# Retention's rotations of queries and keys moved from VectorE to GpSimd, one behind each conditioning load

## The chip, the cores and the metric

One core of a Trainium2 chip runs the whole program in one launch. The metric is the device time of that launch in microseconds. TensorE (PE) multiplies matrices, VectorE (DVE) and ScalarE (ACT) work elementwise and read or write PSUM, GpSimd (POOL) works elementwise on SBUF and issues part of the DMAs, SyncE (SP) issues the others. Each engine takes its instructions in the order in which they are written; semaphores order the engines among each other.

## The reference

One layer of a streaming encoder on 256 tokens of width 2048, all in float32, with the condition vector `c` setting a shift, a scale and a gate for each half of the layer:

```
mod  = silu(c) @ w_ada + b_ada                    # sh1 sc1 gt1 sh2 sc2 gt2, 2048 columns each
h    = modulate(rms_norm(x, g_mix), sh1, sc1)
proj = h @ w_in + b_in                            # rq rk rv rg (1024 each) | aq ak av
q, k = rotate_pairs(rq, cos, sin), rotate_pairs(rk, cos, sin) * RET_DIM ** -0.5
#  rotate_pairs: x1*c - x2*s, x1*s + x2*c on the even and odd columns of each head
ret  = silu(rg) * normed(retention(q, k, rv))     # 4 heads of 256, chunks of 64
att  = window_sink_attention(aq, ak, av, sinks)   # 16 heads of 64
x    = x + gt1 * ([ret, att] @ w_out)
x    = x + gt2 * conv_glu(modulate(rms_norm(x, g_ffn), sh2, sc2), ...)
out  = modulate(rms_norm(x, g_final), f_shift, f_scale)
```

The change is in the line of `rotate_pairs`.

## The kernel before

The matrix products are done in steps. A step is 1024 columns of 128 weight rows. SyncE loads it into `raw`; ScalarE writes its high half `whi` (L643), VectorE the low half `wlo = raw - whi` (L999, helper `lo`), and TensorE multiplies high and low halves in three passes (L1535 to L1537). `whi` and `wlo` have four places each, so ScalarE can make a step's high half only when TensorE has finished the step four before, and the low half follows the high half. All of this up to step 115 is written out by hand, step by step and engine by engine; the rest runs in loops.

The stretch of the change is written as positions `p` = step - 42. Retention's last queries and keys are made at p 2 to 9, its values (`rv`) at p 10 to 25, its gate (`rg`) from p 26 on. Window attention is interleaved: the scores of its first eight heads at p 2 to 5, those of the second eight at p 22 to 25 (L1800, `att_scores`). VectorE takes the scores out of PSUM, adds the mask and takes the maximum (L1199, `scores_out`); in its own order those of the second eight heads stand ahead of the low half of p 26. The second group of these scores (issued on TensorE behind p 23) waits until VectorE has taken out the first two.

The conditioning product `silu(c) @ w_ada` is cut into units of 128 x 1024 weights, 512 KB each. Part of the units go to TensorE in pairs (L1664). The others, numbered n here, go to VectorE, which multiplies each by a column of `c_act` and adds it to `acc` (L1009, helper `ada`): one unit behind each low half from p 0 on, two at p 24 and p 25, so that unit n = 16 is due at p 12, 17 at p 13, and so on up to 27 at p 23, then 28 and 29, 30 and 31. The units of both kinds are loaded by DMAs that GpSimd issues (L529). A unit of VectorE has one of four places in `ada_raw`, so GpSimd waits before unit n until VectorE has added unit n - 4. The loop on GpSimd that issues them also issues the pairs for TensorE where they are due:

```
for n in range(RING, 3 * KT):
    for pair in range(1, PAIRS):
        if UNITS[n - RING] < STEP_P0 + PAIR_AT[pair] <= UNITS[n - RING + 1]:
            pair_units(JOB_SH2, pair)
    dve_unit(n)
```

In the kernel before, GpSimd has nothing else to do in this stretch. The rotation is twelve operations of 128 x 1024 elements, six on the queries `qT` and six on the keys `kT`: four products with cosine or sine, one difference, one sum, all with both inputs and the output in SBUF (`rot_tmp` lies in `xb`). They stand on VectorE behind the unit of a position: two of the queries at p 10 and 11, four at p 14 to 17, the keys' six at p 18 to 23. The first reader of the rotated keys and queries is TensorE's `ret_scores(0)` behind p 27, and VectorE's `token_values` at p 28 waits for all twelve too, as it writes over `rot_tmp`.

At the very end of the kernel GpSimd has three elementwise operations of its own, products of 128 x 512 elements in SBUF (L630).

Of the kernel before, what the change touches and what calls it, by code (L numbers as in the profile page):

```python
# [25 lines left out]
ALU = mybir.AluOpType  # L26
ACT = mybir.ActivationFunctionType

P = 128
D, S, FF = 2048, 256, 5632  # L30
# [3 lines left out]
RH, RD = 4, 256  # L34
# [52 lines left out]
def build(nc, x, c, w_ada, b_ada, g_mix, w_in, b_in, sinks, w_out, g_ffn, w_up, w_conv, b_conv,  # L87
          w_down, w_final_ada, b_final_ada, g_final, rot, decay, masks, eye, out):
    ctx = ExitStack()
    with ctx:  # L90
# [3 lines left out]
        def sem(name):  # L94
            return ctx.enter_context(nc.semaphore(name))
# [30 lines left out]
        cs = arena[:, 2816:3328].rearrange("p (i s) -> p i s", s=S)  # L126
# [4 lines left out]
        qT = arena[:, 6400:8448].rearrange("p (h e s) -> p h e s", e=2, s=S)  # L131
        kT = arena[:, 8448:10496].rearrange("p (h e s) -> p h e s", e=2, s=S)
# [10 lines left out]
        rot_tmp = xb[:, 0, :].rearrange("p (i h s) -> p i h s", i=2, s=S)  # L143
# [20 lines left out]
        rot_in = sem("rot_in")  # L164
# [39 lines left out]
        spill = sem("spill")  # L204
        rot_done = sem("rot_done")
# [66 lines left out]
        def bias_value(job):  # L272

            return 32 * (job + 1) if type(job) is int and job <= JOB_SH2 else 16 * job + 16 * (JOB_DVE + 1)
# [3 lines left out]
        def ada_slot(job, k):  # L278

            if job < 2:  # L280
                return k % (2 * RING)
            if job < JOB_SH2:
                return k % (2 * RING)
            if job == JOB_SH2:
                return PE_SLOTS[k % 2]
            n = rows_before(job) + k
            return n % RING
# [15 lines left out]
        def summed(job, part=1):  # L303

            return job + 1 + part if job == 0 else job + 2
# [178 lines left out]
        def _(pool):  # L484
# [12 lines left out]
            def start_acc(job):  # L497

                a, col = acc[:, acc_of(job), :], column(job)
                before = [j for j in range(job) if acc_of(j) == acc_of(job)]  # L500
                if before and before[-1] < JOB_GT1:
                    pool.wait_ge(ada_red, summed(before[-1]))
                elif before:
                    pool.wait_ge(gt_ps, 2 * (before[-1] - JOB_GT1 + 1))
                nc.gpsimd.memset(a, 0.0).then_inc(acc_zero, 1)
                pool.wait_ge(acc_zero, job + 1)
                if job == 0:
                    for s in range(2):
                        dst = a[0:1, :].rearrange("a (part s n) -> a part s n", part=2, s=2)[:, :, s, :]
                        src = b_ada[0:1, s * D:s * D + 512].rearrange("a (part n) -> a part n", part=2)  # L510
                        pool.dma_start(dst, src).then_inc(bias_in, 16)
                elif job <= JOB_SH2:
                    for j in range(2):
                        first = col + j * (D if job < JOB_SH2 else 512)
                        pool.dma_start(a[32 * j:32 * j + 1, 0:512], b_ada[0:1, first:first + 512]).then_inc(bias_in, 16)
                elif job < JOB_FSC:
                    pool.dma_start(a[0:1, :], b_ada[0:1, col:col + GW]).then_inc(bias_in, 16)
                else:
                    pool.dma_start(a[0:1, :], b_final_ada[col:col + GW].rearrange("(a n) -> a n", a=1)).then_inc(bias_in, 16)

            def load_unit(job, k, slot):

                col, dst = column(job), ada_of_slot(slot).rearrange("p (a n) -> p a n", a=1)
                if job < JOB_SH2:
                    src = ada_2k[:, bass.ds(k, 1), :, col:col + 512]
                    dst = dst.rearrange("p a (s n) -> p a s n", s=2)
                else:
                    src = (ada_k if job < JOB_FSC else fin_k)[:, bass.ds(k, 1), col:col + GW]
                pool.dma_start(dst, src).then_inc(ada_in[slot], 16)  # L529
# [27 lines left out]
            def pair_units(job, n):  # L557

                if job == JOB_SH2 and n == 0:
                    pool.wait_ge(hlo_ready, KT)  # L560
                else:
                    pool.wait_ge(ada_pe, PAIRS * job + n - (0 if job == JOB_SH2 else 3))
                for k in (2 * n, 2 * n + 1):
                    load_unit(job, k, ada_slot(job, k))

            def dve_unit(n):

                job, k = JOB_DVE + n // KT, n % KT
                if n < RING:
                    pool.wait_ge(ada_pe, PAIRS * JOB_SH2 - RING + n // 2 + 1)  # L570
                else:
                    pool.wait_ge(ada_acc, n - RING + 1)
                load_unit(job, k, ada_slot(job, k))

            nc.gpsimd.memset(c_pad[:, :, :], 0.0).then_inc(pad_zero, 1)
            start_acc(0)
            nc.gpsimd.memset(ones[:, :], 1.0).then_inc(ones_ready, 1)
# [6 lines left out]
            def next_acc(job):  # L584

                pool.wait_ge(bias_in, bias_value(job))
                start_acc(job + 1)
# [24 lines left out]
            for n in range(RING, 3 * KT):  # L612
                for pair in range(1, PAIRS):
                    if UNITS[n - RING] < STEP_P0 + PAIR_AT[pair] <= UNITS[n - RING + 1]:
                        pair_units(JOB_SH2, pair)
                dve_unit(n)
            next_acc(7)
            next_acc(8)
            for job in range(JOB_GT1, JOBS - 1):
# [368 lines left out]
        def _(dve):  # L988
# [178 lines left out]
                nc.vector.tensor_copy(arena[:, 2560:2560 + 2 * P], ps[:, 2, 0:2 * P]).then_inc(av_ready, 1)  # L1167
                nc.vector.tensor_copy(av[2], ps[:, 2, 2 * P:3 * P]).then_inc(av_ready, 1)

            def rotate(dst, raw_done, n, i):  # L1170

                ev, od = dst[:, :, 0, :], dst[:, :, 1, :]
                cos, sin = (cs[:, j:j + 1, :].broadcast_to([P, RH, S]) for j in range(2))
                if i == 0:
                    dve.wait_ge(spill, raw_done)
                    dve.wait_ge(rot_in, 16)
                    if n:
                        dve.wait_ge(rot_done, n)
                    ins = nc.vector.tensor_tensor(rot_tmp[:, 0], od, sin, ALU.mult)
                elif i == 1:  # L1180
                    ins = nc.vector.tensor_tensor(rot_tmp[:, 1], ev, sin, ALU.mult)
                elif i == 2:
                    dve.wait_ge(rot_done, n + 2)
                    ins = nc.vector.tensor_tensor(ev, ev, cos, ALU.mult)
                elif i == 3:
                    ins = nc.vector.tensor_tensor(od, od, cos, ALU.mult)
                elif i == 4:
                    dve.wait_ge(rot_done, n + 3)
                    ins = nc.vector.tensor_tensor(ev, ev, rot_tmp[:, 0], ALU.subtract)
                else:  # L1190
                    dve.wait_ge(rot_done, n + 4)
                    ins = nc.vector.tensor_tensor(od, od, rot_tmp[:, 1], ALU.add)
                ins.then_inc(rot_done, 1)

            def scores_out(batch, i):

                t, cols = i % 2, slice(i % 2 * P, (i % 2 + 1) * P)
# [49 lines left out]
            for p in range(P_WO):  # L1247
                if 26 <= p < 30:
                    for i in range(4 * (p - 26), 4 * (p - 25)):
                        scores_out(1, i)  # L1250
                if p == 28:

                    dve.wait_ge(ada_red, summed(JOB_DVE))
                    mod_cols(JOB_SH2, ADA_BANK[JOB_SH2], 0)
                    mod_cols(JOB_DVE, ADA_BANK[JOB_SH2], 8)
                lo_units(STEP_P0 + p)
                if p == 12:
                    add_heads(4, 3)
                    values_out()
                if p == PAIR_AT[-1] + 4:  # L1260
                    pe_rows(JOB_SH2)
                if 6 <= p < 10:
                    for i in range(4 * (p - 6), 4 * (p - 5)):
                        scores_out(0, i)
                    if p == 9:
                        maxima(0)
                    if p % 2:
                        add_heads(4, p // 2 - 3)
                elif p == 13:
                    denominators(0)  # L1270
                elif 14 <= p < 18:
                    rotate(qT, 8 * 3 + 4, 0, p - 12)
                elif 18 <= p < 24:
                    rotate(kT, 8 * 4, 6, p - 18)
                elif p == 28:
                    token_values()
                elif p == 29:
                    maxima(1)
                elif p == 32:
                    denominators(1)  # L1280
                if p in (10, 11):
                    rotate(qT, 8 * 3 + 4, 0, p - 10)
                if p == 11:
                    add_heads(4, 2)
                if p in (30, 34, 38):
                    ret_decay((p - 30) // 4)
                if p >= 39:
                    att_lo(p - 39)
# [752 lines left out]
```

## Time and profile before

| | |
|---|---|
| time of the launch, median of 3 runs | 1210.9 us (1209.73 to 1213.86) |
| the profiled execution | 1214.22 us, of which the span is 1212.5 us |
| busy share of the span | TensorE 97%, VectorE 74%, ScalarE 54%, GpSimd 15% |
| HBM read | 339.87 MB, 282 GB/s over the span |

Times in rows are microseconds from the start of the span unless ns stands beside them. A row of the timeline gives the start, the duration, the engine, the line of the code, the operation, output and inputs, and in brackets the idle time before it with what ended that. The spans of successive instructions of one engine overlap a little, so the distance from start to start says better what an instruction costs in a full queue.

### The profile page before, as it was taken

Reading aid. Unit: us, or ns where it says so; the run is one execution under the profiler, and the core shown is the slowest. Engines: PE = TensorE matmul, PEld = TensorE weight load, DVE = VectorE, ACT = ScalarE, POOL = GpSimd, SP = SyncE. Lnnn points to the kernel's source line nnn. Section 1 sums busy time; section 2 is a strip of 40 time slices with the busy share of each in tenths; the row PEclk is TensorE's granted clock in tenths of the full one; section 3 lists DMA queues with packets and bytes.
Section 4 is the critical chain, followed back from the end, with each engine's and each line's share of the span. In section 5 each row is a group of like instructions: output and inputs, shape, how many; then the busy total and the mean of one; then the engine's idle time right before and its main releaser. Section 6 shows DMA issues by size and latency. Waiting matters only on the chain.

```text
span 1212.5 us, 19607 instructions
## 1 busy us (share of the span) xinstructions
PE 1176.8 (97%) x6800; PEld 986.4 (81%) x6800; DVE 899.0 (74%) x1111; ACT 656.3 (54%) x947; POOL 179.6 (15%) x307
## 2 busy tenths in 40 slices
PE   5999999999999999999999999999999999999995
PEld 3777898777888778888888888888888877888784
DVE  2444568998789887887887887877655666897886
ACT  5433344642754448565565665656655555555652
POOL 6342312221211110010111011000000000120101
PEclk9999999998999999999999999999999999999998
DMA  8999989998879984888888878885565557897841
GB/s 300 376 388 390 371 303 382 371 396 302 311 277 364 358 285 158 299 284 281 284 285 276 289 271 289 278 282 185 182 199 176 196 185 280 294 351 253 310 176 69
DMA packets 167478, 342.73 MB, mean 283 GB/s; under 512 B 10266, under 2 KB 103552, under 8 KB 166784
## 3 DMA queue, kind: packets, MB, share of 16 engines
q1 hardware_dynamic: 129072, 206.13, 49.1%
q0 software_dynamic: 37536, 134.30, 29.8%
q10 hardware_dynamic: 816, 1.58, 0.3%
q8 instruction: 34, 0.56, 0.2%
q14 instruction: 20, 0.16, 0.0%
HBM read 339.87 MB, written 2.10 MB: 282 GB/s over the span
## 4 chain that ended last, share of the span: by engine, by line
PE 83%; DMA 6%; DVE 5%; issue 2%; ACT 1%; POOL 1%; DVEq 0%; SPq 0%; ACTq 0%; POOLq 0%
PE ps L1559 27%; PE ps L1564 14%; PE ps L1535 13%; PE ps L1537 12%; PE ps L1536 12%; DMA ada_raw<-in_w_ada 3%; DVE acc L1009 2%; DMA raw<-in_w_in 2%; DMA arena<-in_w_ada 2%; PE ps L1664 2%; DVE wlo L999 1%; DVE xb L1333 1%; ACT whi L643 1%; PE ps L1611 0%; PE ps L1841 0%
## 5 line engine op out<-in xcount | busy, mean ns | idle before, releaser
L650 ACT ACTIVATE whi<-raw 128x1024 fp32r<-128x1024 f32 x256 | 271.6, 1062 | 286.4 <-PE ps L1564 180.6
L1004 DVE TENSOR_TENSOR wlo<-raw,whi 128x1024 fp32r<-128x1024 f32 x256 | 311.8, 1222 | 104.0 <-ACT whi L650 104.0
L1559 PE MATMUL ps<-hh,whi 128*128 128x512 f32 x1408 | 354.0, 393 | 0.0
L1559 PEld LDWEIGHTS ps<-hh,whi 128*128 128x128 f32 x1408 | 254.0, 189 | 45.9 <-issue 0.4
L1535 PE MATMUL ps<-whi,hh 128*128 128x512 f32 x608 | 243.1, 400 | 2.7 <-DVE wlo L999 1.4
L1537 PE MATMUL ps<-whi,hh 128*128 128x512 f32 x608 | 237.9, 391 | 0.0
L1536 PE MATMUL ps<-wlo,hh 128*128 128x512 f32 x608 | 237.7, 391 | 0.0
L643 ACT ACTIVATE whi<-raw 128x1024 fp32r<-128x1024 f32 x124 | 130.7, 1059 | 189.7 <-PE ps L1537 140.3
L1009 DVE SCALAR_TENSOR_TENSOR acc<-ada_raw,c_act,acc 128x1024 f32<-128x1024 f32 (+1 forms) x176 | 225.1, 1279 | 5.7 <-DMA ada_raw<-in_w_ada 5.0
L1564 PEld LDWEIGHTS ps<-hh,wlo 128*128 128x128 f32 x1408 | 192.1, 190 | 13.7
L999 DVE TENSOR_TENSOR wlo<-raw,whi 128x1024 fp32r<-128x1024 f32 x124 | 151.1, 1220 | 64.6 <-ACT whi L643 64.4
L1564 PE MATMUL ps<-hh,wlo 128*128 128x256 f32 x1408 | 196.3, 282 | 0.0
L1535 PEld LDWEIGHTS ps<-whi,hh 128*128 128x128 f32 x608 | 114.7, 189 | 34.3 <-issue 5.3
L1537 PEld LDWEIGHTS ps<-whi,hh 128*128 128x128 f32 x608 | 114.7, 189 | 24.7
L1536 PEld LDWEIGHTS ps<-wlo,hh 128*128 128x128 f32 x608 | 114.8, 189 | 23.5 <-issue 0.7
L529 POOL DMA_DIRECT2D ada_raw<-in_w_ada x136 | 76.3, 562 | 381.9 <-DVE acc L1009 328.5
L1535 PE MATMUL ps<-hh,whi 128*128 128x256 f32 x416 | 122.4, 294 | 3.2 <-DVE hh L1060 2.3
L1536 PE MATMUL ps<-hh,whi 128*128 128x256 f32 x416 | 118.5, 285 | 0.0
L1537 PE MATMUL ps<-hh,wlo 128*128 128x256 f32 x416 | 118.4, 285 | 0.0
L1535 PEld LDWEIGHTS ps<-hh,whi 128*128 128x128 f32 x416 | 81.5, 196 | 25.8 <-issue 25.8
L1536 PEld LDWEIGHTS ps<-hh,whi 128*128 128x128 f32 x416 | 81.7, 196 | 0.0
L1537 PEld LDWEIGHTS ps<-hh,wlo 128*128 128x128 f32 x416 | 81.6, 196 | 0.0
(161 smaller groups left out, 816.9 us busy)
## 6 DMA issues: line engine op xcount, KB each, us to landing
raw<-in_w_up SPq DMA_DIRECT2D x176, 512.0 KB, 4.4
ada_raw<-in_w_ada POOLq DMA_DIRECT2D x144, 512.0 KB, 7.2
raw<-in_w_down SPq DMA_DIRECT2D x44, 1024.0 KB, 6.5
ada_raw<-in_w_final_ada POOLq DMA_DIRECT2D x64, 512.0 KB, 5.3
raw<-in_w_in SPq DMA_DIRECT2D x52, 512.0 KB, 10.4
arena<-in_w_ada POOLq DMA_DIRECT2D x48, 512.0 KB, 9.1
raw<-in_w_in SPq DMA_DIRECT2D x16, 1024.0 KB, 8.8
raw<-in_w_out SPq DMA_DIRECT2D x16, 1024.0 KB, 8.1
```

Source lines behind the costliest of these rows:

```text
L529: pool.dma_start(dst, src).then_inc(ada_in[slot], 16)
L643: nc.scalar.activation(whi[:, step % RING, :], raw_of(step), ACT.Copy).then_inc(hi_ready, 1)
L650: nc.scalar.activation(whi[:, i % RING, :], raw_of(step0 + i), ACT.Copy).then_inc(hi_ready, 1)
L999: nc.vector.tensor_tensor(wlo[:, step % RING, :], raw_of(step), whi[:, step % RING, :], ALU.subtract).then_inc(lo_ready, 1)
L1004: nc.vector.tensor_tensor(wlo[:, i % RING, :], raw_of(step0 + i), whi[:, i % RING, :], ALU.subtract).then_inc(lo_ready, 1)
L1009: nc.vector.scalar_tensor_tensor(a, w, c_col, a, ALU.mult, ALU.add).then_inc(ada_acc, 1)
L1535: nc.tensor.matmul(out_ap, lhs[0], rhs[0], start=start, stop=False, skip_group_check=skip)
L1536: nc.tensor.matmul(out_ap, lhs[0], rhs[1], start=False, stop=False, skip_group_check=skip)
L1537: return nc.tensor.matmul(out_ap, lhs[1], rhs[0], start=False, stop=True, skip_group_check=skip)
L1559: nc.tensor.matmul(bank_of(m), whi[:, slot, tile(m, j)], hh[:, k0 + j, :, :].rearrange("p i s -> p (i s)"), start=start and j == 0, stop=F ...
L1564: last = nc.tensor.matmul(bank_of(m)[:, 0:S], wlo[:, slot, tile(m, j)], hhi[:, k0 + j, :], start=False, stop=True, skip_group_check=True)
L1664: last = nc.tensor.matmul(ps[row:row + 32, bank, :], c_pad[:, k, :], ada_of_slot(slot)[:, b * 512:(b + 1) * 512], start=n == 0, stop=True, ...
```

## The change

The helper `rotate` moves from VectorE's block to GpSimd's, with the same six kinds of operation, the same shapes and the same waits. On VectorE the calls go away without replacement. On GpSimd a call stands behind each of the issues of units 18 to 29: the six of the queries behind 18 to 23, the six of the keys behind 24 to 29. Nothing else is touched.

```
@@ gpsimd
+            def rotate(dst, raw_done, n, i):
+                ev, od = dst[:, :, 0, :], dst[:, :, 1, :]
+                cos, sin = (cs[:, j:j + 1, :].broadcast_to([P, RH, S]) for j in range(2))
+                if i == 0:
+                    pool.wait_ge(spill, raw_done)
+                    pool.wait_ge(rot_in, 16)
+                    if n:
+                        pool.wait_ge(rot_done, n)
+                    ins = nc.gpsimd.tensor_tensor(rot_tmp[:, 0], od, sin, ALU.mult)
+                elif i == 1:
+                    ins = nc.gpsimd.tensor_tensor(rot_tmp[:, 1], ev, sin, ALU.mult)
+                elif i == 2:
+                    pool.wait_ge(rot_done, n + 2)
+                    ins = nc.gpsimd.tensor_tensor(ev, ev, cos, ALU.mult)
...
+                ins.then_inc(rot_done, 1)
...
                 dve_unit(n)
+                if 18 <= n < 24:
+                    rotate(qT, 8 * 3 + 4, 0, n - 18)
+                elif 24 <= n < 30:
+                    rotate(kT, 8 * 4, 6, n - 24)
@@ vector
-            def rotate(dst, raw_done, n, i):
...
-                elif 14 <= p < 18:
-                    rotate(qT, 8 * 3 + 4, 0, p - 12)
-                elif 18 <= p < 24:
-                    rotate(kT, 8 * 4, 6, p - 18)
...
-                if p in (10, 11):
-                    rotate(qT, 8 * 3 + 4, 0, p - 10)
```

## Rows read from the trace of the kernel before

**Rows 1.** The page: busy time of each engine, and the chain that ended last.
```profile
PE 1176.8 (97%) x6800; PEld 986.4 (81%) x6800; DVE 899.0 (74%) x1111; ACT 656.3 (54%) x947; POOL 179.6 (15%) x307
...
PE 83%; DMA 6%; DVE 5%; issue 2%; ACT 1%; POOL 1%; DVEq 0%; SPq 0%; ACTq 0%; POOLq 0%
```

**Rows 2.** Windows: length, busy time by engine, granted clock (PEclk), DMA share.
```profile
235.00:250.00 15.00, 15.00 (x76) 11.55 (x75) 14.97 (x15) 10.66 (x24) 3.14 (x6) 1.00 1.01 403
...
265.00:280.00 15.00, 15.00 (x83) 11.13 (x82) 13.96 (x12) 4.36 (x5) 4.11 (x8) 1.00 1.01 390
280.00:287.00 7.00, 4.84 (x49) 3.31 (x47) 6.67 (x21) 1.66 (x2) 1.05 (x2) 1.00 1.03 408
...
290.00:296.00 6.00, 6.00 (x29) 4.38 (x28) 3.19 (x6) 0.51 (x1) 0.53 (x1) 0.51 0.86 302
```

**Rows 3.** Waits between 230 and 296 us: total, times, longest.
```profile
DVE acc L1009 <- DMA ada_raw<-in_w_ada: 3.1, 2, 1.9
...
PE ps L1800 <- DVE smx L1199: 2.2, 1, 2.2
```

**Rows 4.** Timeline of VectorE: low halves, units, rotations (L1184, L1186), bank addition (L1031).
```profile
229.50 1.23 DVE L999 TENSOR_TENSOR wlo<-raw,whi 128x1024 fp32r<-128x1024 f32 x1 [0.61 <-ACT whi L643]
...
233.64 1.23 DVE L999 TENSOR_TENSOR wlo<-raw,whi 128x1024 fp32r<-128x1024 f32 x1
...
238.62 1.22 DVE L1184 TENSOR_TENSOR arena<-arena 128x1024 f32<-128x1024 f32 x1
239.76 1.22 DVE L999 TENSOR_TENSOR wlo<-raw,whi 128x1024 fp32r<-128x1024 f32 x1
240.89 1.28 DVE L1009 SCALAR_TENSOR_TENSOR acc<-ada_raw,c_act,acc 128x1024 f32<-128x1024 f32 x1
242.09 1.22 DVE L1186 TENSOR_TENSOR arena<-arena 128x1024 f32<-128x1024 f32 x1
...
270.60 1.28 DVE L1009 SCALAR_TENSOR_TENSOR acc<-ada_raw,c_act,acc 128x1024 f32<-128x1024 f32 x1
...
280.33 1.28 DVE L1009 SCALAR_TENSOR_TENSOR acc<-ada_raw,c_act,acc 128x1024 f32<-128x1024 f32 x1 [1.26 <-DMA ada_raw<-in_w_ada]
281.53 0.69 DVE L1031 TENSOR_TENSOR acc<-ps,acc 128x512 f32<-128x512 f32 x1
```

**Rows 5.** Timeline of TensorE: the second group of scores behind p 23.
```profile
282.69 0.67 PE L1800 MATMUL ps<-arena 64*64 64x128 f32 x16 [2.16 <-DVE smx L1199]
```

**Rows 6.** Timeline of GpSimd: the issues of units 19, of 22 and 23, of 31.
```profile
231.29 0.53 POOL L529 DMA_DIRECT2D ada_raw<-in_w_ada  x1
...
242.04 1.05 POOL L529 DMA_DIRECT2D ada_raw<-in_w_ada  x2
...
272.18 0.53 POOL L529 DMA_DIRECT2D ada_raw<-in_w_ada  x1 [2.94 <-DVE acc L1009]
```

**Rows 7.** Timeline of VectorE and GpSimd at the end of the kernel.
```profile
1194.78 0.69 DVE L1333 TENSOR_TENSOR xb<-xb,arena 128x512 f32<-128x512 f32 x1
...
1195.51 0.69 DVE L1331 TENSOR_TENSOR arena<-ps,gate 128x512 f32<-128x512 f32 x1
...
1195.62 1.29 POOL L630 TENSOR_TENSOR arena<-xb,acc 128x512 f32<-128x512 f32 x1 [49.33 <-DVE xb L1333]
...
1196.23 1.23 DVE L1333 TENSOR_TENSOR xb<-xb,arena 128x512 f32<-128x512 f32 x1
...
1197.55 1.28 POOL L630 TENSOR_TENSOR arena<-xb,acc 128x512 f32<-128x512 f32 x1 [0.63 <-DVE xb L1333]
...
1197.69 1.16 DVE L1351 SCALAR_TENSOR_TENSOR ssq<-ssq 128x1 f32<-128x1 f32 x1
...
1205.94 0.16 DVE L1351 SCALAR_TENSOR_TENSOR ssq<-ssq 128x1 f32<-128x1 f32 x1
```

**Rows 8.** Groups of GpSimd by line and shape: busy time, mean ns, idle before.
```profile
L505 POOL MEMSET acc<- 128x1024 f32 x16 | 15.5, 966 | 197.6 <-PE ps L1626 184.8 <-PE ps L1608 8.0 <-DMA acc<-in_b_ada 4.7
...
L575 POOL MEMSET c_pad<- 128x512 f32 x1 | 0.5, 524 | 0.3 <-POOLq L2031 0.3
```

More of the change, by code:

```diff
@@ L573, in dve_unit @@
                 load_unit(job, k, ada_slot(job, k))
+            def rotate(dst, raw_done, n, i):
[12 more added lines that the diff above has]
+                    ins = nc.gpsimd.tensor_tensor(ev, ev, cos, ALU.mult)
+                elif i == 3:
+                    ins = nc.gpsimd.tensor_tensor(od, od, cos, ALU.mult)
+                elif i == 4:
+                    pool.wait_ge(rot_done, n + 3)
+                    ins = nc.gpsimd.tensor_tensor(ev, ev, rot_tmp[:, 0], ALU.subtract)
+                else:
+                    pool.wait_ge(rot_done, n + 4)
+                    ins = nc.gpsimd.tensor_tensor(od, od, rot_tmp[:, 1], ALU.add)
+                ins.then_inc(rot_done, 1)
             nc.gpsimd.memset(c_pad[:, :, :], 0.0).then_inc(pad_zero, 1)
@@ L1168, in values_out @@
                 nc.vector.tensor_copy(av[2], ps[:, 2, 2 * P:3 * P]).then_inc(av_ready, 1)
-            def rotate(dst, raw_done, n, i):
[L1172 to L1193, printed above, removed]
             def scores_out(batch, i):
```

## The prediction

> **What bounds the kernel now.** I read the page first. TensorE is busy 97% of the span and carries 83% of the chain that ended last; VectorE has 5% of it, GpSimd 1% [rows 1]. So VectorE's work counts only where TensorE has to wait for it, and the question is whether the stretch of the rotations is such a place.
>
> The windows answer that. From 235 to 280 us VectorE is busy 14 to 15 of every 15 us, TensorE has no gap, and the DMA engines are full (share 1.01) [rows 2]. From 280 to 287 us TensorE is busy only 4.84 of 7 us [rows 2]. The waits name the reason: its one wait for the scores' maxima, 2.2 us [rows 3], at 282.69 us, behind p 23 [rows 5]. What it waited for stands in VectorE's order behind everything up to p 25: thirteen low halves, fifteen units, ten rotations. VectorE itself stood still for 3.1 us there, twice, for a unit's DMA [rows 3]. So at 282.69 us TensorE has no slack left: what VectorE is later or earlier there, TensorE is too, until other waits take over. After that there is no wait of TensorE in the hand-written stretch that could give much back, and the loops that follow are TensorE's.
>
> I can add this stretch up. From the low half of p 13 at 233.64 us to the bank addition at 281.53 us [rows 4] VectorE does 13 low halves at 1.13 us from start to start, 15 units at 1.20, 10 rotations at 1.14 [rows 4], 0.4 us of small work and 3.1 us of waits: 14.7 + 18.0 + 11.4 + 0.4 + 3.1 = 47.6 us against 47.9 in the trace. The sum holds.
>
> **What the change takes away.** Twelve operations of 1.14 us on VectorE, 13.7 us. The first two lie at p 10 and 11, where VectorE waits for ScalarE anyway (the low half of p 12 at 229.50 us, 0.61 us [rows 4]); they are worth nothing. The ten behind them lie in the sum: 11.4 us.
>
> **What it adds.** First the length of a rotation on GpSimd. The nearest row is a product of half the size, two SBUF inputs, 1.28 us [rows 7]. GpSimd's fills take 966 ns for 1024 columns and 524 for 512 [rows 8], so about 0.08 us of an operation does not grow with it: 2 x 1.28 - 0.08 = 2.48 us. Bounds: 2.56 if nothing is fixed; 2.3 if a product's fixed part is 0.25 us, three times a fill's. I take 2.48, since the fills are the only rows with two sizes. The Trainium skill ("GPSIMD Engine Reference", section "Performance versus the Vector engine") gives 4497 ns for an addition of 2048 columns, from which 2.25 us is an estimate for 1024. No run here shows that length; by it the sum below would be 2.3 us smaller.
>
> Then what this does to VectorE. The end of the kernel shows it [rows 7]. The sum L1333, two inputs in SBUF, takes 0.69 us alone. Started at 1196.23, in the middle of GpSimd's product (1195.62 to 1196.91), it takes 1.23 and ends 0.55 us after GpSimd: it did nothing until GpSimd was done. L1351, one element, takes 0.16 alone and 1.16 beside the next product, and ends with it. L1331, which has one input in PSUM, runs beside a product at its 0.69. So a GpSimd operation that reads SBUF stops a VectorE operation with two SBUF inputs entirely. Low half and unit, all VectorE does from p 13 to p 25 but 1 us, are of that kind [rows 4]. So I count each rotation not as moved but as made longer: 2.48 us of VectorE's time in place of 1.14.
>
> Those rows have GpSimd first. For a VectorE operation already running when GpSimd comes there is no row. If GpSimd then waits, as I take it, since a stop in one direction was complete, the two engines take turns and the times add. If it runs alongside, the remainder of VectorE's operation is saved: GpSimd issues a unit's DMA 0.30 us after the unit four before it is added (unit 27 ends at 270.60 + 1.28 = 271.88 [rows 4], unit 31 is issued at 272.18 [rows 6]) and needs 0.53 us for it, so the rotation comes some 0.83 us into a low half of 1.13, which saves 0.3 us each time, 3 us in ten; at most a whole operation each, 11 us. The Trainium skill ("SBUF — State Buffer", section "Who interferes with whom") has a rule on this: an exclusive lock, held for the whole instruction by whichever engine comes first, the other fully blocked. By that rule nothing is saved; the rows above agree with it for GpSimd first (1.23 for 0.69 us), and for VectorE first no run here shows it.
>
> Where the rotations come to stand: unit 19 is issued at 231.29 [rows 6], so the queries' second rotation starts at about 231.8 and holds until 234.3. The low half of p 13, at 233.64 before, starts 0.7 us later. Unit 20 waits for unit 16, of p 12; so the third rotation falls into p 13, and one into each position up to p 22 (behind unit 29): ten again. A position there costs 1.13 + 1.20 + 2.48 = 4.8 us in place of 3.5. The first rotation, behind unit 18, falls into p 11, ahead of the 0.61 us for which VectorE waits for ScalarE: it can push that low half of p 12 by about as much, 0 to 0.6 us, taken as 0.
>
> The DMA waits change. GpSimd's queue holds the loads of units and pairs behind the rotations: units 22 and 23, one straight behind the other at 242.04 [rows 6], will be a rotation apart. But four units now last 19 us instead of 14, and unit 31 took 8.15 us from issue to use (272.18 to 280.33 [rows 4, 6]). So the first wait, 1.9 us, goes. The second stays: from the end of unit 27 on no rotation is left ahead of unit 31, only two low halves and three units, 2 x 1.13 + 3 x 1.20 = 5.9 us, against 0.30 + 8.15 = 8.45 us: a wait of 2.5 us where 1.26 stood. With DMA engines less full it may be shorter, down to nothing. I take 1.6, that is +0.3, between -1.3 and +1.2.
>
> The pairs for TensorE come from the same queue, but they wait for TensorE's earlier pairs and are then up to a rotation late; TensorE is itself later by then. No cost. The readers of the rotated tiles (p 27) come more than 10 us behind the last rotation.
>
> Sum at the scores: 0.7 + 10 x (2.48 - 1.14) - 1.9 + 0.3 = +12.5 us. That TensorE uses a low half only some positions later does not help, since what it waits for there is the scores, not a low half.
>
> **The clock.** In the trace the granted clock is 0.51 from 290 to 296 us, its lower level of 1.2 GHz, after the 2.2 us wait and a few microseconds of very small matmuls [rows 2, 5]. Six microseconds at half speed are 2.9 us lost. With some 14 us of waits ahead of that place in the stead of 2.2 the fall may come earlier and last longer; if it lasts twice as long, 2.9 us more go. Between 0 and 2.9 I take 1.
>
> Together +13.5. The profiled execution took 1214.2 us, 3.3 above the median of the runs and just above their spread; on the median 1210.9 + 13.5 = 1224.4 us (1227.7 on the profiled execution's own). A change under 0.3%, 3.6 us, can't be told from none.
>
> **The rivals.**
> - *Taking turns, as summed*: 0.53; 1224.4 us, with a range of its own from 1220 to 1230: rotations at 2.3 to 2.56 us (-1.8, +0.8), clock (-1, +1.9), DMA (-1.6, +0.9), and an empty 0.1 us at each of the twenty changes of turn (+2).
> - *VectorE keeps winning*: its queue is always ready, so GpSimd comes on only when VectorE stands still, and then issues its units late. The time of both still adds, and of each four units one landing of about 8 us is partly open, some 1 us a position on three positions: 1227. For it speaks that VectorE has no gaps there [rows 2]; against it that GpSimd is already waiting when an operation ends. 0.13.
> - *GpSimd does not wait for a running operation*: 3 to 11 us less, around 1217. 0.20, a tenth of the whole at its weak end within 0.3%.
> - *The other side: no blocking at these sizes.* VectorE loses 11.4 us, comes to the scores early, TensorE's 2.2 us go and with them perhaps the fall of the clock, 2.9 us: 1206 to 1209, with 1207 in the middle. It decides from the point where a rotation costs VectorE less than 1.14 us. Two VectorE rows at the end speak against it [rows 7], none for it. 0.07.
> - *The lag is given back later*, by waits of TensorE that no longer occur: its idle time over the whole span is 35.7 us [rows 1], so up to all 13.5 could go, and with 10 to 12 of it gone the time is 1212 to 1215. Since 83% of the chain is TensorE's own work, 0.07, half of it within 0.3%.
>
> Slower by over 0.3%: 0.53 + 0.13 + 0.18 + 0.03 = 0.87; the same 0.06; faster 0.07. The range from 1214 to 1231 leaves out the faster case, the weak ends, and little above.
>
> **What the changed profile would show.** Twelve GpSimd products of 2.3 to 2.6 us between 224 and 283 us, or longer rows where they wait. Low halves and units (L999, L1009) in that stretch at a mean well above 1.22 and 1.28 us, the excess adding to about 25 us. TensorE's waits grow: for L999 from about p 19 on, and for L1199 behind p 23, whose row stands at about 295 us instead of 282.69. A lower DMA share between 235 and 290. The rest moved, not changed. I am wrong if the rows of VectorE keep their length there, if GpSimd's rows overlap running VectorE operations without stretching anything, or if the later part of the span gets shorter.

## The result, and the profile after

| | before | after |
|---|---|---|
| time, median of 8 runs | 1210.56 us (1209.31 to 1217.37) | 1223.13 us (1217.92 to 1225.47) |
| the profiled execution | 1214.22 us, span 1212.5 | 1224.38 us, span 1222.7 |

The ratio is 1.0091, 95% interval 1.0066 to 1.0115: slower by 12.6 us in the medians, 1224.4 us having been forecast. The ratio is taken from the means of the runs; by them the change costs 11.0 us.

The page after, busy time and the chain that ended last, against [rows 1]:

```profile
PE 1178.0 (96%) x6800; PEld 987.1 (81%) x6800; DVE 909.1 (74%) x1099; ACT 656.0 (54%) x947; POOL 211.3 (17%) x319
...
PE 86%; DVE 8%; issue 3%; ACT 1%; DMA 1%; POOL 0%; DVEq 0%; ACTq 0%; POOLq 0%
```

VectorE has twelve instructions less and is busy 10 us more: a stopped operation counts as busy. Its share of the chain goes from 5 to 8%.

The timeline after, of GpSimd, VectorE and TensorE (L1028 is the low half, L1038 the unit, L1060 the bank addition, L1203 the scores taken out, L1798 the scores), against [rows 4, 5]:

```profile
222.68 2.40 POOL L584 TENSOR_TENSOR xb<-arena 128x1024 f32<-128x1024 f32 x1
...
222.70 3.48 DVE L1028 TENSOR_TENSOR wlo<-raw,whi 128x1024 fp32r<-128x1024 f32 x1 [0.94 <-ACT whi L672]
...
230.58 2.56 POOL L586 TENSOR_TENSOR xb<-arena 128x1024 f32<-128x1024 f32 x1
...
230.82 1.27 DVE L1138 TENSOR_TENSOR arena<-ps,gate 128x512 f32<-128x512 f32 x2
...
237.85 1.16 DVE L1028 TENSOR_TENSOR wlo<-raw,whi 128x1024 fp32r<-128x1024 f32 x1
...
238.46 2.79 POOL L591 TENSOR_TENSOR arena<-arena 128x1024 f32<-128x1024 f32 x1
...
255.69 1.21 DVE L1028 TENSOR_TENSOR wlo<-raw,whi 128x1024 fp32r<-128x1024 f32 x1
...
256.60 2.54 POOL L586 TENSOR_TENSOR xb<-arena 128x1024 f32<-128x1024 f32 x1
...
256.82 3.40 DVE L1038 SCALAR_TENSOR_TENSOR acc<-ada_raw,c_act,acc 128x1024 f32<-128x1024 f32 x1
...
260.15 1.21 DVE L1028 TENSOR_TENSOR wlo<-raw,whi 128x1024 fp32r<-128x1024 f32 x1
...
288.46 1.29 DVE L1038 SCALAR_TENSOR_TENSOR acc<-ada_raw,c_act,acc 128x1024 f32<-128x1024 f32 x1 [1.98 <-DMA ada_raw<-in_w_ada]
...
289.67 0.68 DVE L1060 TENSOR_TENSOR acc<-ps,acc 128x512 f32<-128x512 f32 x1
...
290.82 1.13 PE L1798 MATMUL ps<-arena 64*64 64x128 f32 x16 [8.49 <-DVE smx L1203]
```

Read three pairs. At 256.60 GpSimd comes 0.3 us before the end of a low half (256.90); the unit that follows takes 3.40 us instead of 1.28 and ends 1.08 us after GpSimd's 259.14, close to the 1.20 us that a unit costs from start to start [rows 4]. At 237.85 VectorE is first: GpSimd comes at 238.46, the low half ends at 239.01 undisturbed, and GpSimd's row grows to 2.79 and ends 2.24 us after it. At 230.82 two additions with one input in PSUM run beside a rotation at their full speed, as L1331 did in [rows 7].

Groups of VectorE after, from 232 to 279 us, count, busy time and mean ns:

```profile
L1038 DVE SCALAR_TENSOR_TENSOR acc<-ada_raw,c_act,acc 128x1024 f32<-128x1024 f32 x10 | 34.1, 3412 | 0.0
L1028 DVE TENSOR_TENSOR wlo<-raw,whi 128x1024 fp32r<-128x1024 f32 x11 | 13.7, 1249 | 0.0
```

The ten units in this window are what stops, 2.13 us each; ten of the eleven low halves keep their length, the one at p 13 is held 0.45 us. The windows (length, busy time by engine, granted clock, DMA share) against [rows 2]:

```profile
245.00:260.00 15.00, 15.00 (x100) 10.97 (x99) 15.00 (x7) 7.71 (x14) 11.03 (x9) 1.00 0.91 343
260.00:278.00 18.00, 16.64 (x92) 11.04 (x94) 18.00 (x9) 4.67 (x6) 13.37 (x10) 1.00 0.85 297
...
283.00:291.00 8.00, 0.18 (x4) 0.18 (x8) 6.02 (x12) 0.48 (x1) 2.12 (x4) 0.75 0.98 368
291.00:294.00 3.00, 3.00 (x21) 2.28 (x21) 3.00 (x9) 0.00 (x0) 0.18 (x1) 0.50 1.00 408
294.00:297.00 3.00, 3.00 (x8) 2.06 (x7) 2.70 (x6) 0.00 (x0) 0.35 (x2) 0.50 0.78 246
...
300.00:306.00 6.00, 6.00 (x36) 4.66 (x36) 3.44 (x7) 0.75 (x1) 0.53 (x1) 0.72 0.44 156
```

and the waits from 230 to 310 us against [rows 3]:

```profile
PE ps L1798 <- DVE smx L1203: 8.5, 1, 8.5
...
PE ps L1533 <- DVE wlo L1028: 2.2, 2, 1.4
DVE acc L1038 <- DMA ada_raw<-in_w_ada: 2.0, 1, 2.0
```

TensorE stands still for 8.5 us up to 290.82 us. VectorE has no idle time from 232 to 278 us, and then waits once, 2.0 us, for the load of unit 31. The DMA engines, full before, have gaps (shares of 0.91 and 0.85). Where the time went, measured from TensorE's first matmul of p 10 (229.86 us before, 228.53 after): to the second scores 52.8 before, 62.3 after, +9.5; from there to the first scores of retention (301.78 and 311.28 us) 19.1 and 20.5, +1.4; the rest of the span 910.7 and 911.4. So the stretch lost 10.8 us. The +1.4 is the clock's: TensorE has no wait there in either execution, and the granted clock, added up over windows of 2 to 4 us, makes a loss of some 3.4 us before and 4.9 after (an estimate). The remaining 1.8 of the 12.6 are not seen in these two executions; the one before lay 3.7 us above its median, the one after 1.3.

### The profile page after: what moved, and what is told of

It is laid out like the page before. It is cut to its first block, busy times and chain, and to the rows that moved or that the text cites. A ratio compares the mean times of both kernels' runs of the same rounds, so it can differ in the third digit from the quotient of the medians.

```text
span 1222.7 us, 19607 instructions
## 1 busy us (share of the span) xinstructions
PE 1178.0 (96%) x6800; PEld 987.1 (81%) x6800; DVE 909.1 (74%) x1099; ACT 656.0 (54%) x947; POOL 211.3 (17%) x319
## 4 chain that ended last, share of the span: by engine, by line
PE 86%; DVE 8%; issue 3%; ACT 1%; DMA 1%; POOL 0%; DVEq 0%; ACTq 0%; POOLq 0%
PE ps L1557 27%; PE ps L1562 14%; PE ps L1533 13%; PE ps L1535 13%; PE ps L1534 13%; DVE acc L1038 5%; PE ps L1662 2%; DMA ada_raw<-in_w_ada 1%; DVE wlo L1028 1%; DVE xb L1331 1%; PE ps L1645 1%; DVE arena L1329 1%; PE ps L1688 0%; PE ps L1839 0%; ACT whi L672 0%
## 5 line engine op out<-in xcount | busy, mean ns | idle before, releaser
L1038 DVE SCALAR_TENSOR_TENSOR acc<-ada_raw,c_act,acc 128x1024 f32<-128x1024 f32 (+1 forms) x176 | 246.4, 1400 | 5.2 <-DMA ada_raw<-in_w_ada 4.5
L1562 PEld LDWEIGHTS ps<-hh,wlo 128*128 128x128 f32 x1408 | 192.7, 191 | 13.8
L1028 DVE TENSOR_TENSOR wlo<-raw,whi 128x1024 fp32r<-128x1024 f32 x124 | 153.5, 1240 | 58.8 <-ACT whi L672 58.7
L529 POOL DMA_DIRECT2D ada_raw<-in_w_final_ada x64 | 34.0, 531 | 287.1 <-DVE acc L1038 278.5
```

The source lines that it names most:

```text
L1028: nc.vector.tensor_tensor(wlo[:, step % RING, :], raw_of(step), whi[:, step % RING, :], ALU.subtract).then_inc(lo_ready, 1)
L1038: nc.vector.scalar_tensor_tensor(a, w, c_col, a, ALU.mult, ALU.add).then_inc(ada_acc, 1)
L1562: last = nc.tensor.matmul(bank_of(m)[:, 0:S], wlo[:, slot, tile(m, j)], hhi[:, k0 + j, :], start=False, stop=True, skip_group_check=True)
```

## The experiments

Theory A: a GpSimd operation that reads SBUF and a VectorE operation with two SBUF inputs exclude each other, and VectorE's lag reaches TensorE. Theory B: the unit loads come late because they stand behind the rotations in GpSimd's queue.

**Fills in place of the rotations** (no rotation is done):

```
-                    ins = nc.gpsimd.tensor_tensor(rot_tmp[:, 0], od, sin, ALU.mult)   # and the other five
...
+                nc.gpsimd.memset(rot_tmp[:, :, :, :], 0.0).then_inc(rot_done, 1)      # twelve times
```

> Each of the twelve rotations on GpSimd is replaced by a fill of rot_tmp (128 x 2048, some 1.85 us by the fills of the profile), which only writes SBUF; queries and keys stay unrotated. GpSimd's queue stays nearly as full as with the rotations. Theory A (GpSimd's reads of SBUF stop VectorE's operations with two SBUF inputs): nothing stops, L1009's kind keeps its 1.28 us, TensorE's wait for the second scores goes: 1204 to 1209 us. Theory B (the unit loads come late because they stand behind long operations in GpSimd's queue): about three quarters of the change's loss stays, 1217 to 1221 us.

Median 1209.87 us, ratio to before 0.9991 (0.9978 to 1.0004). The fills took 1.83 us each. VectorE from 232 to 282 us:

```profile
L1021 DVE SCALAR_TENSOR_TENSOR acc<-ada_raw,c_act,acc 128x1024 f32<-128x1024 f32 x15 | 19.2, 1282 | 8.7 <-DMA ada_raw<-in_w_ada 8.6
L1011 DVE TENSOR_TENSOR wlo<-raw,whi 128x1024 fp32r<-128x1024 f32 x14 | 17.1, 1218 | 4.8 <-ACT whi L655 4.8
```

Nothing stops, and nothing is lost: theory B falls. But of A's expectation only the first half came true: TensorE still waited 1.6 us for the second scores, and the time is the old one, just above 1204 to 1209.

**No rotation anywhere** (left out on both engines, with its waits):

```
-                    rotate(qT, 8 * 3 + 4, 0, n - 18)      # GpSimd, and the keys'
...
-                dve.wait_ge(rot_done, 12)                 # and TensorE's
```

> No rotation on any engine, the waits for it taken out; queries and keys stay unrotated. It prices what VectorE's freed 13.7 us are worth. If TensorE's 2.2 us wait for the second scores hangs on VectorE's ten rotations, and the fall of the clock on that wait: 1204 to 1209 us. If the unit loads (DMA) hold VectorE there in any case: 1209 to 1211, as before.

Median 1211.85 us, ratio 1.0005 (0.9991 to 1.0019). A window, a wait of VectorE from 232 to 282 us, and two rows of the timeline (unit 31, and the second scores):

```profile
250.00:265.00 15.00, 15.00 (x109) 10.94 (x106) 10.95 (x9) 5.38 (x9) 4.71 (x9) 1.00 1.03 409
```

```profile
DVE acc L1009 <- DMA ada_raw<-in_w_ada: 6.2, 4, 3.3
```

```profile
277.89 1.28 DVE L1009 SCALAR_TENSOR_TENSOR acc<-ada_raw,c_act,acc 128x1024 f32<-128x1024 f32 x1 [1.66 <-DMA ada_raw<-in_w_ada]
...
280.25 0.67 PE L1768 MATMUL ps<-arena 64*64 64x128 f32 x16 [1.36 <-DVE smx L1174]
```

VectorE, freed of 13.7 us, waits for units (6.2 us) and for ScalarE's high halves (6.0 us) instead. The DMA engines are at 1.03, and unit 31 comes only 1.2 us sooner, counted from TensorE's first matmul of p 10 (49.3 us behind it in place of 50.5), and the second scores with it; the median is not lower. So in the kernel before neither VectorE nor the DMA has room in this stretch: time taken off VectorE alone was worth nothing in the medians, time put on it costs.

**Twelve more operations**, the rotations staying on VectorE:

```
+                if 18 <= n < 30:
...
+                    nc.gpsimd.tensor_tensor(spare[:, :, :], cos, sin, ALU.mult).then_inc(extra, 1)   # 128 x 768
```

> The kernel before, with its rotations on VectorE, and besides twelve products of 128 x 768 (cosine times sine into a tile that nobody reads) on GpSimd at the places of the change. By the change's rows one of 768 columns takes some 1.85 us, 1.7 of them in turn with VectorE. Theory A: ten of them in the stretch stop VectorE 17 us, less up to 3 us of DMA waits: 1224 to 1229 us, worse than the change although the operations are shorter. Theory B (late loads behind GpSimd's operations): less than the change, since they are shorter: at most 1221.

Median 1227.11 us, ratio 1.0152 (1.0124 to 1.0179), inside A's range and beyond B's. One of them in the timeline:

```profile
239.45 2.26 POOL L625 TENSOR_TENSOR spare<-arena 128x768 f32<-128x768 f32 x1
...
239.92 2.87 DVE L1018 SCALAR_TENSOR_TENSOR acc<-ada_raw,c_act,acc 128x1024 f32<-128x1024 f32 x1
```

The unit is 1.6 us longer, for a shorter operation: 1.6 for 768 columns, 2.13 for 1024.

**The keys' six alone on GpSimd**, the queries' on VectorE:

```
-                if 18 <= n < 24:
-                    rotate(qT, 8 * 3 + 4, 0, n - 18)      # GpSimd
...
+                elif 14 <= p < 18:
+                    rotate(qT, 8 * 3 + 4, 0, p - 12)      # VectorE, and two at p 10 and 11
```

> The keys' six rotations on GpSimd behind units 24 to 29, the queries' six on VectorE as in the kernel before. By the changed kernel's rows a rotation on GpSimd costs VectorE 2.13 us in place of 1.14. Theory A: six of them make the scores 6 us late, less up to 1.9 us of a DMA wait that goes, plus up to 1 us of the clock: 1214 to 1218 us. If instead the loss needs all ten (VectorE has slack for half of them): within 2 us of the kernel before.

Median 1217.41 us, ratio 1.0044 (1.003 to 1.0058), +5.6 against the median of 1211.81 beside it. TensorE at the second scores:

```profile
287.73 1.13 PE L1825 MATMUL ps<-arena 64*64 64x128 f32 x16 [8.06 <-DVE smx L1226]
```

Counted from the first matmul of p 10 that is 58.4 us in place of 52.8, 5.5 us later for six rotations: the 6 that +1.0 each gives, less some DMA wait (2.2 us in place of 3.1).

**The scores taken out earlier**, in the changed kernel, in a first form:

```
-                if 26 <= p < 30:                  # scores 0-3, 4-7, 8-11, 12-15
+                if 25 <= p < 29:
...
```

> The changed kernel, with the second group's scores taken out of PSUM by VectorE one position earlier (ahead of the low halves of p 25 to 28 in place of 26 to 29). If TensorE's loss comes through the scores, it goes on behind p 23 at about 284.5 us in place of 290.8, then waits up to 3 us behind p 24 for the next scores: 3 to 6 us faster than the change, 1216 to 1220. If it comes through late low halves, nothing changes: 1222 to 1225.

Median 1224.65 us, ratio 1.0125 (1.0104 to 1.0145), no better than the change. This says nothing against A yet, for the edit made a new knot:

```profile
300.01 0.29 DVE L1203 CUSTOM_DVE_ANT_0 arena<-ps,arena 128x128 f32<-128x128 f32 x1 [2.77 <-PE ps L1798]
```

```profile
301.43 0.47 PE L1533 MATMUL ps<-whi,hh 128*128 128x512 f32 x1 [1.56 <-DVE mod_col L1078]
...
304.27 0.80 PE L1533 MATMUL ps<-whi,hh 128*128 128x512 f32 x1 [1.90 <-DVE xb L1240]
```

VectorE waited at p 28 for the last scores, and behind it stood the copies (L1078) that free a bank for TensorE's p 26. The second form leaves the last four scores where they were:

```
-                if 26 <= p < 30:
...
+                for i in {25: range(4), 26: range(4, 8), 27: range(8, 12), 29: range(12, 16)}.get(p, ()):
+                    scores_out(1, i)
```

> The changed kernel with the same order of the scores (p 25, 26, 27, 29), so that the last four no longer stand ahead of the shifts and scales that free a bank for p 26. If the loss is tied to the place of the scores: TensorE goes on at about 285 us in place of 290.8, and 3 to 6 us of the 12.6 come back, 1217 to 1220. If VectorE's lag as a whole is what TensorE gets, through whatever it needs next: 1222 to 1225.

Median 1219.61 us, ratio 1.0064 (1.0048 to 1.0081): 3.5 us below the change's median and 7.8 above that of the kernel before beside it; the intervals of this ratio and the change's overlap. TensorE:

```profile
284.68 1.13 PE L1797 MATMUL ps<-arena 64*64 64x128 f32 x16 [2.32 <-DVE smx L1203]
...
290.16 0.67 PE L1797 MATMUL ps<-arena 64*64 64x128 f32 x16 [0.39 <-DVE smx L1203]
```

So part of the loss hung on the place of the scores, by the medians about a quarter. The size is not settled: this execution, the fastest of its four, reached retention's first scores 75.7 us behind its first matmul of p 10, against 71.9 before and 82.8 in the change. What is left shows there as TensorE's waits for low halves and scores, 2.7 us each; that VectorE's lag makes them is argued, not shown apart.

**The same order in the kernel before.**

> The kernel before, with the second group's scores taken out by VectorE at p 25, 26, 27 and 29 in place of 26 to 29. If TensorE's 2.2 us wait behind p 23 is worth its length: 1207 to 1209 us. If VectorE, held by the DMA of unit 31, is next to be late (for the scores behind p 24): 1210 to 1212, no change.

Median 1208.79 us, ratio 0.9974 (0.9964 to 0.9984): faster than both kernels, and the best here. The windows around the scores:

```profile
280.00:287.00 7.00, 7.00 (x57) 5.91 (x56) 7.00 (x22) 1.23 (x2) 1.37 (x3) 1.00 0.91 331
287.00:290.00 3.00, 3.00 (x8) 1.93 (x6) 2.96 (x6) 0.00 (x0) 0.53 (x1) 0.51 0.85 287
290.00:296.00 6.00, 6.00 (x40) 4.86 (x40) 5.97 (x18) 2.85 (x6) 0.53 (x1) 0.96 0.74 281
```

TensorE has no gap left from 280 to 287 us, where it was busy 4.84 of 7 [rows 2]. The granted clock falls as before, though TensorE did not wait, but it is back at 0.96 in the window from 290 to 296 us, where it was 0.51.

**The last three rotations later**, in the changed kernel:

```
-                elif 24 <= n < 30:
-                    rotate(kT, 8 * 4, 6, n - 24)
+                elif n in (24, 25, 26, 35, 36, 37):
+                    rotate(kT, 8 * 4, 6, (24, 25, 26, 35, 36, 37).index(n))
```

> The changed kernel with the keys' last three rotations behind units 35, 36 and 37 in place of 27, 28 and 29, that is behind the scores of p 26, where VectorE waited for TensorE. VectorE comes to the scores 3 x 2.13 = 6.4 us earlier, and the readers of the keys (p 27) are still 15 us away: 1215 to 1219 us. If the time of the operations counts wherever they stand: 1222 to 1225.

Median 1224.03 us, ratio 1.0091 (1.0071 to 1.011): a miss. VectorE (unit 31, a low half behind the scores) and TensorE (second scores, and the matmul that waits for `token_values`, L1240):

```profile
287.69 1.28 DVE L1038 SCALAR_TENSOR_TENSOR acc<-ada_raw,c_act,acc 128x1024 f32<-128x1024 f32 x1 [1.54 <-DMA ada_raw<-in_w_ada]
...
295.23 3.59 DVE L1028 TENSOR_TENSOR wlo<-raw,whi 128x1024 fp32r<-128x1024 f32 x1
```

```profile
290.04 1.13 PE L1798 MATMUL ps<-arena 64*64 64x128 f32 x16 [5.62 <-DVE smx L1203]
...
306.25 0.50 PE L1533 MATMUL ps<-whi,hh 128*128 128x512 f32 x1 [3.17 <-DVE xb L1240]
```

VectorE had the 6.4 us, and waited for the DMAs of units 28 to 31 in most of them (four waits, 4.3 us together, where the change has one of 2.0); the rotations then stopped its low halves behind the scores, and TensorE waited there. A third part of the miss lies ahead of the place of the edit:

```profile
230.11 4.02 DVE L1038 SCALAR_TENSOR_TENSOR acc<-ada_raw,c_act,acc 128x1024 f32<-128x1024 f32 x1
230.14 0.53 POOL L529 DMA_DIRECT2D ada_raw<-in_w_ada  x1
230.68 2.35 POOL L586 TENSOR_TENSOR xb<-arena 128x1024 f32<-128x1024 f32 x1
...
234.78 0.79 PE L1533 MATMUL ps<-whi,hh 128*128 128x512 f32 x1 [4.49 <-DVE arena L1138]
```

The queries' second rotation stopped a unit, and TensorE's wait for the queries' bank became 4.49 us, where the change's execution has 1.37. The edit touches nothing there, so the changed kernel may lose these 3.1 us in some of its executions too; no trace shows how often. Without them the second scores, counted from TensorE's first matmul of p 10, would stand 4.0 us sooner than in the change (61.4 less 3.1, against 62.3), so the edit did bring VectorE to them earlier; 2.3 us were lost again behind them (22.7 us to retention's first scores in place of 20.5).

## Why the prediction was right

**The mechanism** was the one forecast: twelve rows of GpSimd of 2.4 to 2.8 us, one VectorE operation stopped by each, TensorE's wait behind p 23 grown from 2.2 to 8.5 us. The fills and the extra operations separate it from late loads. Low halves were to grow as well as units; from p 14 on only the units did. *VectorE keeps winning* is not seen: no row of GpSimd is longer than 2.79 us, so it waited at most for the rest of one operation.

**VectorE first** was the open half. The change's rows at 237.85 and 255.69 answer it for an operation that VectorE began before GpSimd was at the issue of the unit's load: GpSimd waits for it. The rule of the Trainium skill ("SBUF — State Buffer", section "Who interferes with whom") agrees with these rows in both directions: GpSimd's row is 2.40 us where it came first and 2.79 where it came 0.55 us early.

The answer is not whole. In seven rows of the other runs a VectorE operation began while GpSimd was issuing the load ahead of a rotation or product. Its row starts 0.1 to 0.6 us before GpSimd's, and yet it stood still until GpSimd was done. The unit at 230.11 of the last run is one: GpSimd's row of 2.35 us was not delayed, and the unit ended 1.1 us behind it. The low half at 295.23 there is another. Beside a fill this does not happen: with the fills a low half that began at 232.13, while the load issued at 232.06 was under way, took its 1.23 us. So the start of a row does not tell who goes first; what decides it stays open.

**The length of a rotation** was taken too large: 2.48 us. Where GpSimd came first a row is 2.40. What it costs in turn is less still: GpSimd ends 2.25 us behind VectorE's operation, VectorE's next ends 1.08 us behind that, and a unit costs 1.20 anyway, so 2.25 + 1.08 - 1.20 = 2.13. Ten times 2.13 - 1.14 is 9.9 us where 13.4 stood. The estimate from the Trainium skill ("GPSIMD Engine Reference", section "Performance versus the Vector engine"), 2.25 us, is below the 2.40 of a row and nearer to the cost in turn.

**The small terms**: the low half of p 13 was held 0.45 us, not 0.7. Of 3.15 us of DMA waits 2.0 remained, at unit 31, so -1.15 and not -1.6. The first rotation, taken at 0, made TensorE's wait for the queries' bank 1.37 us (ending at 231.55 us) instead of 1.05, and the low half of p 13 began 0.25 us later, counted from TensorE's first matmul of p 10. Together 9.9 + 0.45 - 1.15 + 0.25 = 9.45 us at the scores; measured 9.5, forecast 12.5. The clock was taken at 1 and measured at 1.4: TensorE works at its lower level from 290.8 to 297 us, and again for part of 300 to 306 (0.72). That VectorE was busy 14 to 15 of every 15 us was read too high: from 250 to 265 us it is 13.1, with one of the two DMA waits in it, which the sum had.

So the traces give +10.8 us, and the means +11.0, where 13.5 were forecast; that the medians lie at +12.6 and so nearer is luck of the executions. The term that was too large is the rotations' in the sum, by 3.5 us.

**One rival was mispriced.** "No blocking" was put at 1206 to 1209 us. The fills are that case, and gave 1209.9, no rotation at all 1211.9: what holds VectorE once it is free are the loads of the units (8.6 us of waits with the fills), at the end that of unit 31, which the sum had (the second wait stays) and the rival had not. TensorE's 2.2 us were worth their length only when the scores moved ahead of that unit.

**The lag given back later** did not happen: 910.7 and 911.4 us from retention's first scores on.

## What to carry to other kernels

Before work is moved from VectorE to GpSimd, look at what VectorE does at the same time: beside operations with two SBUF inputs a GpSimd operation that reads SBUF (all of them here read two tiles) was not parallel work but the same work made longer, 2.13 us for 1.14; beside operations with an input from PSUM, or as a fill, it cost VectorE nothing. Price the freed time too, by leaving the work out: here it was worth nothing, as VectorE then waited for loads and high halves. When an engine waits for another, ask first whether the awaited operation must stand so late in the other's order: moving three of four groups of scores one position up was worth more than taking all rotations off the engine.

## What was not expected of the hardware

GpSimd's fill of 128 x 2048 took 1.83 us beside VectorE's units and left them at 1.28: an operation that only writes SBUF did not stop the other engine. A GpSimd operation that has to wait for VectorE loses no start-up time by it: 2.24 us from the end of VectorE's operation to its own end, against 2.40 where it came first. A VectorE operation whose row starts before GpSimd's can still be the one that stands still, as above. And TensorE's clock did not go by the length of its wait. Before, it worked some 7 us at 1.2 GHz, from 289 us on, 6 us behind its wait of 2.2 us in the midst of matmuls of one and two columns (286.8 to 290.1 us). In the change it was some 6 us right behind a wait of 8.5, and 3.5 more after the small matmuls. With the scores taken out earlier in the kernel before there was no wait, and some 3.4 us were spent at the lower level; with the fills there was a wait of 1.6 us and the same small matmuls, and the clock stayed at 1.00.
